# Expert rows gathered in quarters and turned by VectorE instead of TensorE

### What is the reference?

```python
def hier_moe(h, w_rg, b_rg, w_re, b_re, w_gate, w_up, w_down):
    ...
    top_v, top_i = lax.top_k(e_in, EXPERT_TOPK)          # 2 of the 8 experts of the chosen group
    ...
    for g in range(N_EXPERT_GROUPS):
        a = jnp.einsum('nd,edf->nef', hf, w_gate[g])     # 1024 -> 256, per expert
        u = jnp.einsum('nd,edf->nef', hf, w_up[g])
        act = jax.nn.silu(a) * u * combine[:, g, :, None]
        out = out + jnp.einsum('nef,efd->nd', act, w_down[g])
```

### What does the change do?

From step 3 on a gather is four indirect DMAs. Each fills 256 of the 1024 columns of `xg`, in pieces of 1 KB: partition 32a+i gets in its block g the quarter a of the row of place 32g+i. The indices for this (`part_u`) are made from the table of rows by 16 small matmuls, which spread 32 of its rows over the four partition quarters, and one VectorE instruction; this is done once for the 16 pairs and once for the 8 further steps. With the rows laid out like this, VectorE's transpose of 32x32 blocks, one instruction over 128x1024, writes into PSUM what the eight transposes of TensorE wrote. It is done after the activation of step s for step s+2, and it now counts `turned`. Steps 0 to 2 are as before.

```diff
+QUARTER = P // 4
+PE_SLOTS = 3
...
+    c["c_quarter"] = (k // QUARTER)[:, None]
...
+        p_part = ps[1][:, 3, P:P + 4 * STEPS].rearrange("p (g q) -> p g q", g=4)
...
-                pe.wait_ge(xg_in[s % 3], 16 * (s // 3 + 1))
+                pe.wait_ge(xg_in[s % 3], 16)
...
+            def part_rows(first, n):
+                for a in range(4):
+                    at_a = slice(QUARTER * a, QUARTER * (a + 1))
+                    for g in range(4):
+                        last = pe.matmul(p_part[at_a, g, first:first + n], ident[:, QUARTER * g:QUARTER * (g + 1)], tabf[:, 0, 0:n],
+                                         start=True, stop=True)
+                last.then_inc(part_made, 1)
...
             pe.wait_ge(table_ready, 1)
+            part_rows(0, PAIRS)
             turn_slot(0)
...
                 project(s)
-                if s in (0, 2):
-                    turn_slot(s + 1)
                 if s == 0:
+                    turn_slot(1)
...
+                if s == 1:
+                    pe.wait_ge(over_ready, 1)
+                    part_rows(PAIRS, OVER_PAIRS)
                 if s > 0:
                     down(s - 1)
                     if s == 1:
                         turn_slot(2)
-                    elif s + 2 < STEPS:
-                        turn_slot(s + 2)
...
             def gather(s):
                 q = pair_of(s)
+                if s >= PE_SLOTS:
+                    pool.wait_ge(part_ready, 1 + (q >= PAIRS))
+                    quarters = rows_dram.rearrange("s (a n) -> (s a) n", a=4)
+                    for g in range(4):
+                        nc.gpsimd.indirect_dma_start(xg[s % 3][:, HID * g:HID * (g + 1)], None, quarters,
+                                                     bass.IndirectOffsetOnAxis(ap=part_u[:, g, q:q + 1], axis=0),
+                                                     bounds_check=4 * S - 1, oob_is_err=False).then_inc(xg_in[s % 3], 16)
+                    return
...
+                V.tensor_tensor(v, tab, back_by, ALU.add)
                 return V.drain()
+
+            def parts(first, n):
+                V.wait_ge(part_made, 1 + (first > 0))
+                V.tensor_scalar(part_u[:, :, first:first + n], p_part[:, :, first:first + n], 4.0, quarter[:, 0:1], ALU.mult, ALU.add)\
+                    .then_inc(part_ready, 1)
+
+            def turn_parts(s):
+                V.wait_ge(xg_in[s % 3], 16 + 64 * (s // 3))
+                V.wait_ge(xT_ready, s)
+                V.transpose(ps[0][:, 2:4, :].rearrange("p c (k g i) -> p g (c k) i", g=4, i=QUARTER),
+                            xg[s % 3][:].rearrange("p (g j k) -> p g k j", g=4, k=KC)).then_inc(turned, 1)
...
+            parts(0, PAIRS)
             rows_slot(0)
...
                 if s == 1:
                     rows_slot(2)
+                    parts(PAIRS, OVER_PAIRS)
+                if PE_SLOTS <= s + 2 < STEPS:
+                    turn_parts(s + 2)
```

More of the change, by code:

```diff
@@ L175, in program @@
         row_u = sb("row_u", [P, STEPS], mybir.dt.uint32)
+        quarter = sb("quarter", [P, 1])
         out_u = sb("out_u", [P, STEPS], mybir.dt.uint32)
@@ L307, in program @@
         zero, slot_row = at("zero", 158, [P, D]), at("slot_row", 186, [P, 4, 2 * TT])
+        part_u = at("part_u", 187, [P, 4, STEPS], mybir.dt.uint32)
         place_r = [at(f"place_r{j}", 54 + 2 * j, [P, TT, P], F32R) for j in range(2)]
@@ L365, in program @@
         rows_saved, table_ready = sem("rows_saved"), sem("table_ready")
+        part_made, part_ready = sem("part_made"), sem("part_ready")
         xg_in, y_out = ([sem(f"{n}{i}") for i in range(3)] for n in ("xg_in", "y_out"))
@@ L400, in program @@
             (cos[:], d["c_cos"].rearrange("(t p) f -> p t f", p=P)), (sin[:], d["c_sin"].rearrange("(t p) f -> p t f", p=P)),
-            (order[:], d["c_order"]), (iota[:], d["c_iota"]), (token[:], d["c_token"]),
+            (order[:], d["c_order"]), (iota[:], d["c_iota"]), (quarter[:], d["c_quarter"]), (token[:], d["c_token"]),
             (ffn_kp[:], d["ffn_norm_2"][0].rearrange("(p k) -> p k", p=P)),
```

### Where does the old version spend its time?

The page is one execution under the profiler, slowest core; times in us unless marked ns, Lnnn a source line. Parts: engine busy times, 40 slices in busy tenths (PEclk is TensorE's granted clock), DMA queues, the critical chain, the costliest instruction groups (busy, mean ns, idle before and its releaser), DMA issues.

```text
span 1325.7 us, 19141 instructions
## 1 busy us (share of the span) xinstructions
PE 1281.3 (97%) x7536; PEld 927.3 (70%) x7536; DVE 610.6 (46%) x1013; ACT 381.4 (29%) x755; POOL 694.8 (52%) x716
## 2 busy tenths in 40 slices
PE   7999989999999999999999999899998999999997
PEld 7788768787788767888887987688877433333333
DVE  3252361448892583626855788543315321111115
ACT  5211272422333583112133643431103111111111
POOL 6577636676675302767774455866751333433330
PEclk9999999999999999999999999999999999999999
DMA  6623211422132200242222114542283799999965
GB/s 237 183 64 112 95 33 44 151 105 96 64 128 96 96 1 9 92 159 92 96 80 80 49 49 160 221 161 96 95 346 146 271 403 385 385 384 390 403 274 200
DMA packets 85743, 216.41 MB, mean 163 GB/s; under 512 B 23493, under 2 KB 32405, under 8 KB 72085
## 3 DMA queue, kind: packets, MB, share of 16 engines
q1 hardware_dynamic: 62844, 199.23, 40.1%
q0 software_dynamic: 13392, 8.43, 2.1%
q10 hardware_dynamic: 9416, 7.51, 1.8%
HBM read 252.85 MB, written 25.96 MB: 210 GB/s over the span
## 4 chain that ended last, share of the span: by engine, by line
PE 81%; DVE 6%; POOL 4%; ACT 3%; DVEq 2%; DMA 1%; issue 1%; ACTq 1%; POOLq 1%; SPq 0%
PE ps L144 17%; PE ps L146 17%; PE ps L145 17%; PE ps L1150 12%; PE ps L1166 6%; POOL w_lo L1227 2%; PE ps L1140 2%; PE ps L813 1%; POOL w_hi L1224 1%; ACTq L1415 1%; PE ps L934 1%; DVE pr L2070 1%; PE ps L1018 1%; ACT pr L1385 1%; POOLq L1225 1%
## 5 line engine op out<-in xcount | busy, mean ns | idle before, releaser
L1227 POOL TENSOR_TENSOR w_lo<-stage,w_hi 128x512 fp32r<-128x512 f32 (+1 forms) x292 | 388.8, 1364 | 11.0 <-issue 0.7
L1224 POOL CAST w_hi<-stage 128x512 fp32r<-128x512 f32 (+1 forms) x292 | 190.8, 697 | 365.6 <-PE ps L146 356.6
L144 PE MATMUL ps<-hi,w_hi 128*128 128x512 f32 (+1 forms) x608 | 236.9, 390 | 0.7 <-ACTq L1584 0.5
L145 PE MATMUL ps<-hi,w_lo 128*128 128x512 f32 (+1 forms) x608 | 235.0, 386 | 0.0
L146 PE MATMUL ps<-lo,w_hi 128*128 128x512 f32 (+1 forms) x608 | 235.0, 386 | 0.0
L144 PE MATMUL ps<-w_hi,hi 128*128 128x512 f32 (+1 forms) x488 | 177.0, 363 | 4.9 <-POOL w_lo L1227 4.3
L145 PE MATMUL ps<-w_hi,lo 128*128 128x512 f32 (+1 forms) x488 | 175.3, 359 | 0.0
L146 PE MATMUL ps<-w_lo,hi 128*128 128x512 f32 (+1 forms) x488 | 175.2, 359 | 0.0
L1150 PE MATMUL ps<-w_gu,xT 128*64 128x512 f32 x736 | 163.0, 595 | 0.4 <-DVE xT L2412 0.4
L144 PEld LDWEIGHTS ps<-hi,w_hi 128*128 128x128 f32 x608 | 114.2, 188 | 27.4 <-issue 3.0
L146 PEld LDWEIGHTS ps<-lo,w_hi 128*128 128x128 f32 x608 | 114.2, 188 | 23.2
(11 more groups left out here) (477 smaller groups left out, 1727.9 us busy)
## 6 DMA issues: line engine op xcount, KB each, us to landing
stage<-w_in SPq DMA_DIRECT2D x84, 512.0 KB, 4.3
w_gu<-w_gate SPq DMA_DIRECT2D x32, 1024.0 KB, 12.4
w_gu<-w_up SPq DMA_DIRECT2D x32, 1024.0 KB, 14.4
w_dn<-w_down SPq DMA_DIRECT2D x32, 1024.0 KB, 10.8
stage<-w_out SPq DMA_DIRECT2D x16, 512.0 KB, 4.5
stage<-w_ssd_branch SPq DMA_DIRECT2D x16, 512.0 KB, 4.5
stage<-w_in SPq DMA_DIRECT2D x20, 256.0 KB, 3.0
stage<-w_attn_branch SPq DMA_DIRECT2D x8, 512.0 KB, 4.0
```

The source lines that it names most:

```text
L144: pe.matmul(out, x[0], w[0], start=first, stop=False)
L145: pe.matmul(out, x[1], w[0], start=False, stop=False)
L1224: nc.gpsimd.tensor_copy(hi[:, b, k, 0:n], stage[:, b, k, 0:n])
L1227: last = nc.gpsimd.tensor_tensor(lo[:, b, k, 0:n], stage[:, b, k, 0:n], hi[:, b, k, 0:n].bitcast(F32), ALU.subtract)
```

### What were the times without the change?

| | before |
|---|---|
| time, median of 3 runs | 1328.22 us |
| span of the profiled execution | 1325.7 us |
| its time among the runs | 1327.35 to 1331.69 us |
| TensorE matmul busy | 1281.3 us (97%) |
| VectorE busy | 610.6 us (46%) |
| GpSimd busy | 694.8 us (52%) |
| memory moved by DMA | 216.41 MB, mean 163 GB/s |
| one regular step of the experts' stage (chain) | 11.78 us |
| an indirect DMA's issue on GpSimd, mean of one | 1.01 us |
| the first gather's wait on the chain | 4.29 us |

### Faster or slower?

Change in run time: +0.33%.

The kernel takes 1333.62 us (median of 7 runs, 1331.56 to 1340.47) against 1329.37 us before (7 runs): a ratio of 1.0033, 95% interval 1.0021 to 1.0045. It became slower by about a third of a per cent, 4.2 us. The profiled execution has a span of 1331.7 us against 1325.7. Of these 6.0 us 1.8 lie ahead of the experts' stage, whose first gate/up pass (the multiplication by the gate and up weights of one step) starts at 1028.94 against 1027.13 us. From the first gate/up pass to the last it is 4.3 us.

What follows compares the result with a forecast made beforehand. TensorE, which never waits in the experts' stage, was taken to set the end, with DMA allowing only part of the gain: 22.9 - 2.1 - 3 = 18 us, said as 17, for 1311 us, 8 times in 10 between 1305 and 1325.

Steps and rivals of the forecast that it cites:

- The gain on TensorE: Experts' stage: eight transposes, 1.09 us a step, leave TensorE's path in 21 steps, 22.9 us, or 20.8 after added matmuls.
- the new small matmuls: Two added sets of 16, priced 2.1 us each; the first falls into a wait for gathered rows, the second on the path.
- That VectorE has the time: VectorE, busy about 3 us in 20 in the experts' stage, turns the rows in idle time, two steps ahead of use.
- That some 3 us of waiting for weights come late in the stage: DMA falls behind 1.7 us in each of some six and a half rounds, 11 us, against about 8 us to spare.
- the tightest load: Weight load issued near 1155.5, taken to land 14.0 us later, about 8 us before its use at 1177.9.
- The slower end as I had it: Quartered gathers land late behind the weight queue; each step waits 2 us for rows, 21 us more, 1349 us; chance slower 0.12.
- the limit of DMA: Experts' stage: three steps need 33.2 us of full transfer, about 0.6 us more for quarters, against 32.1 us of TensorE.

### Why was the prediction wrong?

The forecast was 1311 us, some 17 us less than before; the kernel took 1333.6 us, 4.2 us more than before. The steps of the forecast in turn, where a step of the kernel is the work on two experts' rows and a pass the multiplication by their gate and up weights:

- **The gain on TensorE: 21 transposes of 1.09 us, 22.9 us, less 2.1 us for the new small matmuls.** Right in kind, a little large. A step without waits takes 10.89 us instead of 11.78, which is 0.89 us, because 0.2 us of each former transpose had covered the wait for the turned activation (0.24 us on the chain before, 0.44 after). The pass of the last step followed at 10.9 us even before, so 19 steps gained 0.89, 17.0 us, and steps 0 to 3 gained 1.2 us in a run that gathered whole rows: 18.2 us. Each set of small matmuls was 0.9 us busy, not 2.1 us.
- **That VectorE has the time.** Right: one transposing instruction over 128x1024 took 2.05 us; with whole rows gathered and VectorE turning them (the blocks then stand in the wrong places, but the work is the same), the kernel took 1325.3 us, below the 1328.7 us of the kernel before on that chip. The Trainium skill, "VectorE: DVE Perf Modes", section "The three transpose paths", says that VectorE turns 32x32 blocks independently and not a whole 128x128. That is why the rows were gathered in quarters; the traces here time the instruction and do not show its blocks.
- **That some 3 us of waiting for weights come late in the stage.** This is the step that failed. It took the regular weights for the tightest load, with 8 us to spare by the median landing of 14.0 us; the load that it meant landed after 17.7 us, 4.7 us before its use. Far tighter were the weights of the overflow steps (every third step, for tokens beyond 64 of an expert, of which there are none here), which GpSimd loads by index in the same queue as the gathers. They are empty, move no bytes and were left out of the sum, but TensorE waits for them all the same. The last of them had landed only 0.4 to 1.1 us before its use. The three further gathers put its issue off by 3.9 us (4.9 us measured against the start of the step, as the scatter ahead of them came later too), and two shorter steps brought its use 1.8 us nearer. Issued later it landed sooner, after 9.4 to 13.3 us in place of 15.2 to 16.0, but TensorE still waited 11.0 us in all in five overflow steps.
- **The clock.** Left out of the forecast. After three of these waits, and after a hold-up at step 3 (next point), the gate/up pass took 8.7 to 10.1 us instead of 7.0, with the granted clock at 0.83 to 0.91 of full speed in those stretches, some of the time at 1.2 GHz in place of 2.4: 9.1 us more over all passes, 7.4 us of it behind the three waits.
- **The first gather in quarters.** VectorE's transpose of step 3 waited 5.5 us for its rows and held up the activation of step 2 behind it: 2.0 us on the path.
- **The slower end as I had it**, rows that land late and 2 us a step for it, is not what came: after step 3 VectorE waited for rows twice more, 1.6 us in all, and TensorE never did for it. What stood behind the gathers in the queue was late.

The sum over the stage: -18.2 + 11.0 + 9.1 + 2.0 = +3.9 us, and the trace has +4.3 us from the first gate/up pass to the last.

The main cause of the measured outcome is thus that the four gathers of a step delay the issue of the empty overflow loads on GpSimd, while DMA is so full that the last of these needs 9 to 13 us to land: TensorE waited 11.0 us for them, and the passes behind three of the waits took 7.4 us more at the lower clock, together as much as the change had gained. Each half was taken away alone. The changed kernel took 4.2 us more than the kernel before on the same chip. With only the order of issue changed, so that the empty loads go first, it took 4.9 us less (1323.9 us), and with the empty loads left out after step 5 4.5 us less (1323.9 us); so about 9 us of the outcome hang on them. With DMA relieved of a third of the weights' bytes and the late order kept, it took 11.8 us less (1316.6 us) without one wait for weights; and then changing the order made no difference (1316.6 us).

The length of the waits alone does not make these 9 us. With the empty loads first TensorE still waited 8.1 us for weights, only 2.9 us less; from step 3 on the slow passes cost 1.7 us in place of 9.1 us, and that is the larger part. With whole rows gathered it waited 11.9 us, more than in the changed kernel, no pass of the stage was slow, and the time was 1325.3 us. This holds for the other runs too: the mean granted clock over the whole program was 0.986 to 0.990 in all seven runs of the changed kernel, 0.990 to 0.994 with the empty loads first and 0.991 to 0.995 with whole rows.

That the limit of DMA would take back a part was forecast. Where the empty loads were gone, TensorE waited 4.1 us for regular weights late in the stage (3 us forecast), at 400 GB/s and a share of 100%; the nearness of the two is in part luck, as the spare time was 4.7 us and not 8. What the forecast did not see is that an empty load pays for the full queue too. The 5 us from 1316.6 to 1311 that remain with DMA relieved are the hold-up at step 3, with a wait of 4.8 us and a pass that took 1.9 us more in that run, and the gain of 18.2 us in place of 20.8, against the 3 us of waits that were forecast and do not come there.

The Trainium skill, "DMA: Bandwidth & Descriptors", section "Issuing engines are not separate DMA queues", says that DMAs of all issuing engines run on the same 16 DMA engines and interleave there. The traces agree: the empty loads of GpSimd landed 12.1 us (median) after their issue while SP's weights filled 89% of those engines, and 5.3 us after it when, issued first, they met 58%.

What stays open: the part of the clock and of the hold-up at step 3 was read from traces and not taken away alone, and no run shows why the clock fell after some waits and not after others as long.

### What carries over to other kernels?

Before a queue is given more to issue, look at what stands behind it, and take the spare time of each load that something waits for, those that move no bytes too, and from that load's own landing: here 0.4 to 1.1 us decided, where the median of the group made 3.3 us of it, and the large loads had 4.7 us where their median made 8 us of it. Where DMA is busy all the time, a shorter step buys little, since each load is due sooner and, issued in the same order, landed hardly sooner (15.1 to 15.8 us against 15.2 to 16.0 with whole rows gathered); the runs with fewer weights to load show how to tell this from an order of issue. A wait can cost more than its length, so the granted clock behind it is read with it. And an instruction that may wait for a gather belongs behind the work in its queue that doesn't need it.

### What did the runs show of the hardware that was not expected?

An indirect DMA all of whose places are out of bounds is not free: it took 1.0 us of GpSimd and 0.3 us to the next, and landed after a median of 12.1 us (the up weights) while the weight loads filled 89% of the DMA engines. Of four issued in a row the last took longest, 15.2 to 16.0 us in the kernel before, where the median of all was 13.2 us. The fall of TensorE's clock did not go by the length of the wait: after 2.3 us of idle time a pass took 8.8 us (empty loads first), after 3.8 us one took 7.1 us (no empty loads after step 5). A float32 transpose of 32x32 blocks over 128x1024 took 2.05 us on VectorE, less than twice the 1.23 us of the multiplication of the same shape.
